# Attention scores with the high and low key parts side by side in one matmul, added in the probs buffer

## What was changed

For each chunk one matmul takes 256 columns, the high keys and the low keys, and leaves their two products side by side. The scores of a pair then fill two banks: the old turn bank's number (5) and the first bank of the values (6); the transposes move to bank 4. ScalarE copies the low products to the probs buffer, VectorE adds the high products to them there, and mask, maximum and exponential work in that buffer. The scores wait for the values that used the shared bank, and the values for the additions that empty it. The first two pairs' steps move by 3 and 1 jobs, and the first two values' steps by 1 or 2.

```diff
-SCORE_BANK, TURN_BANK, VALUE_BANK = 4, 5, 6
+TURN_BANK, SCORE_BANK, VALUE_BANK = 4, 5, 6
...
-PAIR_STEPS = [tuple(j + n for n in (0, 1, 2, 3, 4, 6, 7)) for j in (10, 19, 28, 35)] + [
+PAIR_STEPS = [tuple(j + n for n in (0, 1, 2, 3, 4, 6, 7)) for j in (13, 20, 28, 35)] + [
...
-VALUE_STEPS = [tuple(PAIR_STEPS[s][-1] + n for n in (2, 4, 5)) for s in (1, 3)] + [
+VALUE_STEPS = [tuple(PAIR_STEPS[s][-1] + n for n in steps) for s, steps in ((1, (0, 1, 3)), (3, (0, 1, 3)))] + [
...
+VALUES_BEFORE_SCORES = [sum(values[0] < step[0] for values in VALUE_STEPS) for step in PAIR_STEPS]
+SCORES_BEFORE_VALUES = [sum(step[0] <= values[0] for step in PAIR_STEPS) for values in VALUE_STEPS]
...
-    scores_bank = bank[:, SCORE_BANK, :].rearrange("p (c n) -> p c n", n=P)
+    scores_banks = bank[:, SCORE_BANK:VALUE_BANK + 1, :].rearrange("p b (c r n) -> p b c r n", r=2, n=P)
+    pair_probs = probs[:, :, :, :].rearrange("p s (b c) n -> p s b c n", b=2)
...
                 if s:
-                    pe.wait_ge(exp_done, s)
+                    pe.wait_ge(scores_added, s)
                 else:
                     pe.wait_ge(rstd2_ready, 1)
+                    pe.wait_ge(*drained(EARLY - 1))
+                if VALUES_BEFORE_SCORES[s]:
+                    pe.wait_ge(attended, VALUES_BEFORE_SCORES[s])
                 for c in range(NC):
-                    for part in range(2):
-                        mm = nc.tensor.matmul(scores_bank[:, c, :], queries[:, s % 4, c, :],
-                                              keys[:, s % GROUPS, part, c * CHUNK:(c + 2) * CHUNK],
-                                              start=part == 0, stop=part == 1)
+                    mm = nc.tensor.matmul(scores_banks[:, c // 2, c % 2, :, :], queries[:, s % 4, c, :],
+                                          keys[:, s % GROUPS, :, c * CHUNK:(c + 2) * CHUNK], start=True, stop=True)
...
+                pe.wait_ge(scores_added, SCORES_BEFORE_VALUES[i])
                 for c in range(NC):
                     mm = three(values_bank[:, c, :, :], [v[:, c, :] for v in (v_hi, v_lo)],
...
+            def copy_low(s):
+
+                act.wait_ge(scores_done, s + 1)
+                if s >= 2:
+
+                    act.wait_ge(pT_done, s - 1)
+                A.activation(pair_probs[:, s % 2, :, :, :], scores_banks[:, :, :, 1, :], ACT.Copy).then_inc(low_copied, 1)
+
             def exponentials(s):
 
                 act.wait_ge(negm_ready, s + 1)
-                if s >= 2:
-
-                    act.wait_ge(pT_done, s - 1)
                 for c in range(NC):
-                    A.activation(probs[:, s % 2, c, :], scores_bank[:, c, :], ACT.Exp, bias=negm[:, c:c + 1],
+                    A.activation(probs[:, s % 2, c, :], probs[:, s % 2, c, :], ACT.Exp, bias=negm[:, c:c + 1],
...
+                if j in MAX_AT:
+                    copy_low(MAX_AT[j])
                 if j in EXP_AT:
                     exponentials(EXP_AT[j])
...
                 if step == 0:
 
-                    dve.wait_ge(scores_done, s + 1)
-                    V.tensor_scalar(scores_bank[:, 0, 0:CHUNK], scores_bank[:, 0, 0:CHUNK], halo_mask, None,
+                    dve.wait_ge(low_copied, s + 1)
+                    V.tensor_tensor(pair_probs[:, s % 2, :, :, :], scores_banks[:, :, :, 0, :], pair_probs[:, s % 2, :, :, :],
+                                    ALU.add).then_inc(scores_added, 1)
+                elif step == 1:
+                    dve.wait_ge(scores_added, s + 1)
+                    V.tensor_scalar(probs[:, s % 2, 0, 0:CHUNK], probs[:, s % 2, 0, 0:CHUNK], halo_mask, None,
                                     ALU.add).then_inc(masked, 1)
-                elif step == 1:
                     dve.wait_ge(masked, s + 1)
-                    V.tensor_reduce(mx[:, :], scores_bank, AX.X, ALU.max).then_inc(max_ready, 1)
+                    V.tensor_reduce(mx[:, :], probs[:, s % 2, :, :], AX.X, ALU.max).then_inc(max_ready, 1)
```

More of the change, by code:

```diff
@@ L250, in build_program @@
     uahi_ready, ualo_ready = sem("uahi_ready"), sem("ualo_ready")
-    scores_done, masked, max_ready, top_ready, negm_ready, exp_done = map(
-        sem, ("scores_done", "masked", "max_ready", "top_ready", "negm_ready", "exp_done"))
+    scores_done, low_copied, scores_added, masked, max_ready, top_ready, negm_ready, exp_done = map(
+        sem, ("scores_done", "low_copied", "scores_added", "masked", "max_ready", "top_ready", "negm_ready", "exp_done"))
     den_ready, rden_ready, probs_ready, pT_done, pthi_ready, ptlo_ready = map(
@@ L263, in out_bank @@
         if (t, begin, end) == OUT_PARTS[-1]:
-            return bank[:, SCORE_BANK, 0:end - begin]
+            return bank[:, TURN_BANK, 0:end - begin]
         c = begin // WIDE
@@ L449, in merged_turned @@
                     at = c * WIDE + k * P
-                    mm = nc.tensor.transpose(bank[:, SCORE_BANK + n % 2, k * P:(k + 1) * P],
+                    mm = nc.tensor.transpose(bank[:, TURN_BANK + n % 2, k * P:(k + 1) * P],
                                              merged[:, t, at:at + P], ident[:, :])
@@ L596, in merged_hi @@
                 A.activation(m_hi[:, c * 4:c * 4 + 4, t * P:(t + 1) * P],
-                             bank[:, SCORE_BANK + n % 2, :].rearrange("p (k n) -> p k n", n=P), ACT.Copy,
+                             bank[:, TURN_BANK + n % 2, :].rearrange("p (k n) -> p k n", n=P), ACT.Copy,
                              scale=0.5).then_inc(mhi_ready, 1)
@@ L822, in merged_lo @@
                 V.scalar_tensor_tensor(m_lo[:, c * 4:c * 4 + 4, t * P:(t + 1) * P],
-                                       bank[:, SCORE_BANK + n % 2, :].rearrange("p (k n) -> p k n", n=P), 0.5,
+                                       bank[:, TURN_BANK + n % 2, :].rearrange("p (k n) -> p k n", n=P), 0.5,
                                        f(m_hi[:, c * 4:c * 4 + 4, t * P:(t + 1) * P]), ALU.mult,
```

## The computation

```python
h = rms_norm(x, norm_pre)                       # x: 2048 x 1024, float32
xa, b, c, za, q, k, v, zb, ga, gb = split(h @ w_in)
u_a = b * causal_conv3(c * xa) * silu(za)
y_a = u_a @ w_proj_a
# chunks of 64 tokens; each sees its own and the previous chunk: 128 keys
scores = q . k * 64 ** -0.5                     # 16 query heads, 2 key heads, head size 64
m = maximum(max(scores), sink)
p = exp(scores - m)
probs = p / (sum(p) + exp(sink - m))
u_b = (probs @ v) * silu(zb)
y_b = u_b @ w_proj_b
out = (sigmoid(ga) * y_a + sigmoid(gb) * y_b) @ w_out
return x + rms_norm(out, norm_post)
```

## Where the time went without the edit

| what | before |
|---|---|
| time, median of 3 | 294.35 us |
| profiled execution, slowest core (all cores 289.9 to 292.4) | 292.4 us |
| TensorE matmul busy | 281.1 us, 96% |
| VectorE busy | 189.7 us, 65% |
| ScalarE busy | 161.0 us, 55% |
| share of the chain that ended last: TensorE | 94% |
| of it the scores (L413) | 2% |
| 64 score matmuls, 128 columns, mean duration of one | 272 ns |
| 400 projection matmuls of one of the three products (256 columns and two more forms), mean | 288 ns |

### One profiled run, no edit

One profiled execution on the slowest core, in us unless ns is written; L12 is line 12 of the kernel. 1 busy time (PEld: TensorE's weight loads), 2 busy tenths in 40 slices (PEclk: granted clock), 3 DMA queues, 4 the chain that ended last, 5 costly groups with the idle time before them and its releaser, 6 DMA issues.

```text
span 292.4 us, 5504 instructions; the slowest of 8 cores (289.9 to 292.4 us)
## 1 busy us (share of the span) xinstructions
PE 281.1 (96%) x1898; PEld 261.8 (90%) x1898; DVE 189.7 (65%) x266; ACT 161.0 (55%) x288; POOL 3.1 (1%) x12
## 2 busy tenths in 40 slices
PE   5799999999999999999999999999999999999991
PEld 5699999999999999999999988888888888888891
DVE  1573997977785669687675857565583664478242
ACT  3467966755474355558535785967553615526020
POOL 1001000000000000000000000000000000000000
PEclk9599999999999999999999999999999999999997
DMA  6999959764646526364534454364473549433021
GB/s 144 279 315 332 258 203 212 284 220 134 217 134 230 192 97 213 96 221 140 196 147 143 152 194 163 128 230 145 157 222 126 180 129 317 165 87 132 0 74 72
DMA packets 15370, 51.75 MB, mean 177 GB/s; under 512 B 1840, under 2 KB 2096, under 8 KB 15344
## 3 DMA queue, kind: packets, MB, share of 16 engines
q1 hardware_dynamic: 15200, 51.39, 54.4%
q10 hardware_dynamic: 144, 0.02, 0.1%
HBM read 50.35 MB, written 1.05 MB: 176 GB/s over the span
## 4 chain that ended last, share of the span: by engine, by line
PE 94%; DMA 3%; SPq 1%; DVE 1%; issue 0%; ACT 0%; DVEq 0%; POOLq 0%; ACTq 0%
PE bank L349 89%; DMA w_raw<-pieces 3%; PE bank L413 2%; PE bank L426 1%; PE bank L450 1%; SPq L322 0%; DVE x_rows L1009 0%; DVE w_lo L737 0%; DVEq L307 0%; ACT w_hi L547 0%; PE bank L458 0%; POOLq L307 0%; PE bank L399 0%; SPq L312 0%; PE bank L463 0%
## 5 line engine op out<-in xcount | busy, mean ns | idle before, releaser
L747 DVE TENSOR_TENSOR w_lo<-w_raw,w_hi 128x1024 fp32r<-128x1024 f32 x87 | 104.4, 1220 | 29.4 <-ACT w_hi L558 29.1
L349 PE MATMUL bank<-h_hi,w_hi 128*128 128x256 f32 (+2 forms) x400 | 115.3, 288 | 3.4 <-DVE w_lo L737 3.4
L349 PE MATMUL bank<-h_lo,w_hi 128*128 128x256 f32 (+2 forms) x400 | 114.5, 286 | 0.0
L349 PE MATMUL bank<-h_hi,w_lo 128*128 128x256 f32 (+2 forms) x400 | 114.4, 286 | 0.0
L558 ACT ACTIVATE w_hi<-w_raw 128x1024 fp32r<-128x1024 f32 x87 | 87.7, 1051 | 13.2 <-PE bank L349 10.7
L349 PEld LDWEIGHTS bank<-h_hi,w_hi 128*128 128x128 f32 x400 | 77.0, 193 | 3.9 <-issue 3.9
L349 PEld LDWEIGHTS bank<-h_hi,w_lo 128*128 128x128 f32 x400 | 77.2, 193 | 0.0
L349 PEld LDWEIGHTS bank<-h_lo,w_hi 128*128 128x128 f32 x400 | 77.1, 193 | 0.0
L349 PE MATMUL bank<-w_hi,ua_hi 128*128 128x512 f32 (+1 forms) x72 | 26.7, 370 | 0.0
L349 PE MATMUL bank<-w_hi,ua_lo 128*128 128x512 f32 (+1 forms) x72 | 26.4, 366 | 0.0
L349 PE MATMUL bank<-w_lo,ua_hi 128*128 128x512 f32 (+1 forms) x72 | 26.3, 366 | 0.0
(11 more groups left out here) (100 smaller groups left out, 284.7 us busy)
## 6 DMA issues: line engine op xcount, KB each, us to landing
w_raw<-pieces SPq DMA_DIRECT2D x87, 512.0 KB, 4.5
w_raw<-pieces SPq DMA_DIRECT2D x6, 256.0 KB, 9.2
x_rows<-x_own SPq DMA_DIRECT2D x2, 512.0 KB, 12.4
out<-x_rows SPq DMA_DIRECT2D x4, 256.0 KB, 2.3
stage<-x_turned SPq DMA_DIRECT2D x3, 320.0 KB, 8.5
gpost<-norm_post SPq DMA_DIRECT2D x1, 512.0 KB, 8.4
stage<-x_turned SPq DMA_DIRECT2D x2, 160.0 KB, 3.9
stage<-x_halo SPq DMA_DIRECT2D x1, 256.0 KB, 13.6
```

Of the source, the lines that this page charges most:

```text
L349: mm = nc.tensor.matmul(dst, s, v, start=first and n == 0, stop=last and n == 2)
L747: V.tensor_tensor(w_lo[:, p % RING, :], w_raw[:, p % RAW, :], f(w_hi[:, p % RING, :]), ALU.subtract).then_inc(wlo_ready, 1)
```

## Expected

TensorE was taken to bound the kernel; 3.1 us won at the scores, with copies, additions and moved steps costing nothing, took 294.35 us to 291.3 us, range 290.5 to 292.9 us; faster by over 0.2% had 0.91.

## Timing with the edit

Change in run time: -0.43%.

The changed kernel takes 293.86 us, the kernel before 295.18 us beside it (medians of 21 runs each). The ratio is 0.9957, 95% interval 0.9943 to 0.9971: faster, by 0.9 to 1.7 us, where 3.1 us were forecast. The ratio leaves out the few slow runs, which took over 308 us. The forecast of 291.3 us started from 294.35 us; in the runs made beside the changed kernel the kernel before was 0.8 us longer.

A forecast was written before the change was run, and what follows sets the result against it.

The forecast's parts named there:

- The gain at the scores: Score blocks on TensorE: four 256-column matmuls take 0.48 us, eight blocks fall from 6.96 to 3.82 us, 3.1 us less.
- The copies and additions are free: Eight copies on ScalarE, about 0.60 us each, and eight additions on VectorE, about 0.69 us each, fit those engines' room.
- The forecast's way to a slower kernel: Copy and addition ahead of weight splits delay low weight parts, costing TensorE about 4.5 us, ending about 295.7; slower 0.04.
- the moved values wait for probs that have most of a job of about 2.9 us to be split: At the moved value steps: splitting the turned probs has most of a job's time, so no wait was priced.
- VectorE's free share: VectorE's room for the added work: busy 14.87 of 20 us in the densest stretch, TensorE busy throughout.
- the stretch that the forecast took as the densest: The 20 us in which ScalarE was put at 15.48 us busy, VectorE at 14.87, and TensorE throughout.

## Looking back

### Why the prediction was wrong

The forecast was 291.3 us, 3.1 us below 294.35 us; measured were 293.86 us, 1.3 us below the 295.18 us of the kernel before beside it. Most of what is missing is one new wait of TensorE, which the forecast had at nothing. Below, "the middle part" is the part of the kernel from the first transposes of the values to those of the merged rows, which holds all the attention steps; it fell from 203.1 or 203.2 to 201.4 or 201.5 us on every core.

**The gain at the scores was right.** The forecast was that four matmuls of 256 columns take 0.48 us where eight of 128 took 0.84 us, 3.1 us over eight pairs. The trace shows 0.48 us for seven blocks (0.47 for one of them) and 0.55 us for the eighth, against 0.84 or 0.85 and 1.08 us: 3.90 against 7.00 us, 3.1 us less. With the wide matmuls cut in two again and all else left as changed, the blocks are back at 0.84 us and the middle part goes from 201.4 to 204.4 us: 3.0 us hang on the wide matmuls, with half as many weight loads, alone.

**The copies and additions are free, as forecast.** They take 590 and 691 ns, and a kernel that has them and the narrow matmuls is no slower in the middle part (204.4 us) than one that has the old scores and the moved steps alone (204.4 to 204.6 us). The forecast's way to a slower kernel, weight parts made late by them, did not occur: behind the loading phase, that is from the start of the middle part on, TensorE waits for no weight part.

**The step that failed: "the moved values wait for probs that have most of a job of about 2.9 us to be split".** On that ground the forecast put the moved steps at nothing. The main cause of the missing gain is one new wait of 1.2 us ahead of the first product with the values, on all eight cores; from start to start of the matmuls around it, it costs 1.4 us. A job is a block of 24 projection matmuls. Before, the probs of the second pair were split beside job 26, which has no weight split, and the product came after job 28; now both stand at job 27. The time between the transposes and the product is indeed that job, 95.3 to 98.4 us. But VectorE does not come to the probs within it: job 27 is the second of four jobs that share a set of weights, it has two weight splits, and they stand ahead of the probs in VectorE's queue. The second split waits for a high part that ScalarE makes only after the probs' high part (96.14 to 97.2 us), runs until 98.5 us, and only then comes the probs' low part, until 99.1 us; TensorE starts at 99.59 us. With this one subtraction put ahead of the two splits the wait is gone, the middle part is 0.8 to 1.0 us shorter on every core, and the kernel takes 0.9927 of the time before (0.9903 to 0.9951) instead of 0.9957 (0.9943 to 0.9971). With the moved steps alone in the old kernel the same wait appears (1.1 us) and the middle part grows by 1.3 us. The second moved product lies beside the first of four jobs, which has no weight split, and it does not wait.

The forecast counted VectorE's free share and the length of a job, and did not read the order of the queue within that job. The share could not have shown the wait: in the kernel before, VectorE was busy 14.32 of 20 us between 80 and 100 us, where the wait arose, less than the 14.87 us of the stretch that the forecast took as the densest (from 40 to 60 us it was 16.96 us).

**The sum.** 3.1 us won and 1.4 us lost are 1.7 us, which is what the middle part lost. Moving the subtraction gives back 0.9 us, not all of the 1.4, because the next wait is 0.4 us: the third pair's scores share a bank with the first values and wait until VectorE has taken these out. Of the 2.6 us between forecast and measured time, 1.4 us are the wait and 0.8 us the kernel before, which took 295.18 us in these runs and not 294.35 us; the other 0.4 us are open.

**What stays open.** The ratio of the changed kernel stands for 1.3 us (0.9 to 1.7 us), and the middle part's 1.7 us lie at the edge of that. In the executions that the experiments compare, the mean span over all cores goes with the middle part: 291.82 us before, 289.27 us with the subtraction moved (2.55 less; middle part 2.6 less), 293.35 us with the moved steps alone (1.5 more; 1.3), 293.17 us with the narrow matmuls (1.35 more; 1.25). The slowest core, which the metric takes, lies 1.4 us above that mean before, and 1.65, 2.0 and 1.9 us in the three; the changed kernel has 1.75 us in its own runs. From run to run this distance scatters by 0.3 to 0.6 us. In the profiles the part behind the merged rows takes 51.6 to 52.2 us on every core of all five kernels, so the difference should lie in the loading phase, which the cores leave up to 4 us apart, and in which the change alters only the numbers of banks and the moved steps alone alter nothing. Whether it is chance or an effect of the change on the slowest core was not tried. It explains none of the wait above, which is in the trace of every core.

### What to carry to other kernels

A step that is moved closer to its source must be checked against the queue that makes the source, instruction by instruction in that one job: an engine that is idle for a third of the span (VectorE is busy 67% of it) can still have two of its longest instructions exactly there. Where TensorE is never idle, two narrow products against the same stationary operand are better issued as one wide one (0.48 against 0.84 us for four pairs here), even if other engines with room to spare then have to add the halves. And a wait taken away shows the next one: price a repair by the second release in line, not by the length of the first wait.

### What the runs showed of the hardware

A matmul of 128 columns costs 105 ns in a row (0.84 us for eight), one of 256 columns 119 to 120 ns (0.48 us for four), one of 512 columns 227 ns (10.91 us for 48), all with granted clock 1.00, the 2.4 GHz level; halving a 256-column matmul saves only 14 to 15 ns of 119 or 120. Each of these matmuls has its own weight load, so the rows do not tell what the matmul costs without one. The Trainium skill, page "TensorE: Matmul & The Clock Gate", section "Back-to-back issue gap", says that the spacing in a row is set by weight load and matmul together and gives about 81 ns for 128 columns and 131 ns for 512; the first half fits these rows, where every matmul comes with a load, but they do not prove it; the numbers do not agree, and for these fp32r products the measured ones hold. That two products accumulate in one place made no difference (0.84 us with and without it). The exponential got slower with its input in SBUF, where it now works in place, instead of PSUM, 483 against 454 ns for 128 x 128, while the mask's addition on 64 columns, moved from PSUM to SBUF, got faster, 247 against 290 ns.
